# Hybrid decoder step: the last heads' states in other buffers, and head 7's state products inside the output projection

**Trace summary.** One profiled execution on the slowest core, in us unless ns is written; L12 is line 12 of the kernel. 1 busy time (PEld: TensorE's weight loads), 2 busy tenths in 40 slices (PEclk: granted clock), 3 DMA queues, 4 the chain that ended last, 5 costly groups with the idle time before them and its releaser, 6 DMA issues.

```text
span 1487.0 us, 23079 instructions
## 1 busy us (share of the span) xinstructions
PE 1459.3 (98%) x8482; PEld 1295.0 (87%) x8482; DVE 1148.7 (77%) x1308; ACT 934.9 (63%) x978; POOL 86.1 (6%) x97
## 2 busy tenths in 40 slices
PE   9999999999999989999999999999999999999997
PEld 8899889999999979989888888888888888888885
DVE  5766677554555697777888988988889888898987
ACT  5344555334333765463867878778687787877875
POOL 1023110000000100210300000000000000000011
PEclk9999999999999999999999999999999999999999
DMA  8587825997455623442999999999999999999994
GB/s 232 143 123 146 142 79 174 283 295 215 117 155 156 199 85 116 146 141 68 397 409 409 409 363 394 361 399 393 358 394 372 393 392 360 389 381 384 397 338 163
DMA packets 213732, 404.05 MB, mean 272 GB/s; under 512 B 13487, under 2 KB 130507, under 8 KB 213534
## 3 DMA queue, kind: packets, MB, share of 16 engines
q1 hardware_dynamic: 203120, 373.62, 72.1%
q0 software_dynamic: 6320, 22.21, 5.1%
q10 hardware_dynamic: 4222, 7.26, 1.3%
HBM read 372.76 MB, written 30.28 MB: 271 GB/s over the span
## 4 chain that ended last, share of the span: by engine, by line
PE 87%; DVE 8%; ACT 2%; issue 1%; POOL 1%; DMA 1%; ACTq 0%; DVEq 0%; POOLq 0%
PE bank L534 26%; PE bank L536 25%; PE bank L535 25%; PE bank L1233 1%; DVE dense_lo L1975 1%; PE bank L831 1%; PE bank L775 1%; POOL expert_rows L2778 1%; PE bank L714 1%; PE bank L1047 1%; PE bank L761 1%; DVE w_lo L2476 1%; DMA expert_rows<-arena,IDX 1%; ACT dense_hi L1461 1%; DVE arena L2115 0%
## 5 line engine op out<-in xcount | busy, mean ns | idle before, releaser
L2476 DVE TENSOR_TENSOR w_lo<-arena,w_hi 128x2048 fp32r<-128x2048 f32 (+1 forms) x280 | 596.5, 2165 | 76.8 <-ACT w_hi L1816 75.6
L1816 ACT ACTIVATE w_hi<-arena 128x2048 fp32r<-128x2048 f32 (+1 forms) x280 | 501.8, 1820 | 116.1 <-PE bank L536 105.6
L534 PE MATMUL bank<-w_hi,xg_hi 128*128 128x512 f32 x704 | 275.7, 392 | 0.9 <-DVE w_lo L2476 0.7
L536 PE MATMUL bank<-w_hi,xg_lo 128*128 128x512 f32 x704 | 274.2, 389 | 0.0
L535 PE MATMUL bank<-w_lo,xg_hi 128*128 128x512 f32 x704 | 274.2, 389 | 0.0
L1975 DVE TENSOR_TENSOR dense_lo<-ring,dense_hi 128x2048 fp32r<-128x2048 f32 (+1 forms) x77 | 165.5, 2149 | 125.2 <-ACT dense_hi L1461 125.2
L1461 ACT ACTIVATE dense_hi<-ring 128x2048 fp32r<-128x2048 f32 (+1 forms) x78 | 140.5, 1802 | 136.4 <-PE bank L536 106.8
L534 PEld LDWEIGHTS bank<-w_hi,xg_hi 128*128 128x128 f32 x704 | 132.2, 188 | 31.2 <-issue 3.1
L536 PEld LDWEIGHTS bank<-w_hi,xg_lo 128*128 128x128 f32 x704 | 132.2, 188 | 27.5
L535 PEld LDWEIGHTS bank<-w_lo,xg_hi 128*128 128x128 f32 x704 | 132.3, 188 | 26.9
L534 PE MATMUL bank<-h_hi,dense_hi 128*128 128x320 f32 x448 | 142.8, 319 | 2.4 <-DVE h_lo_a L2045 1.3
(11 more groups left out here) (473 smaller groups left out, 2349.7 us busy)
## 6 DMA issues: line engine op xcount, KB each, us to landing
arena<-in_w_moe_down SPq DMA_DIRECT2D x176, 512.0 KB, 6.8
arena<-in_w_moe_gate SPq DMA_DIRECT2D x128, 512.0 KB, 7.3
arena<-in_w_moe_up SPq DMA_DIRECT2D x128, 512.0 KB, 7.2
arena<-in_w_moe_gate SPq DMA_DIRECT2D x64, 384.0 KB, 4.3
arena<-in_w_moe_up SPq DMA_DIRECT2D x64, 384.0 KB, 5.3
ring<-in_w_in_ab SPq DMA_DIRECT2D x32, 512.0 KB, 8.9
ring<-in_w_in_c SPq DMA_DIRECT2D x32, 512.0 KB, 4.7
expert_rows<-ZERO SPq DMA_DIRECT2D x12, 1024.0 KB, 7.5
```

Source lines behind the costliest of these rows:

```text
L534: mm(out, left[0], right[0], start=start, stop=False)
L536: return mm(out, left[1], right[0], start=False, stop=stop)
L1816: fn(WH[SLOT_OF[p]][:, 0:unit_size(p)], STAGE[:, s, 0:unit_size(p)], ACT.Copy).then_inc(S("unit_hi"), 1)
L2476: v.tensor_tensor(WL[w][:, 0:n], STAGE[:, s, 0:n], WH[w][:, 0:n].bitcast(F32), ALU.subtract).then_inc(S("unit_split"), 1)
```

**Timings so far.**

- median of 3 executions: 1488.48 us (1486.31 to 1491.12)
- the profiled execution, its span: 1488.8 us, 1487.0 us
- TensorE busy, share of the span: 1459.3 us, 98%
- VectorE: 1148.7 us, 77%
- ScalarE: 934.9 us, 63%
- GpSimd: 86.1 us, 6%
- mean granted TensorE clock: 0.996 of full speed
- chain that ended last: TensorE 87%, VectorE 8%, ScalarE 2%

**Computes.**

```
def _hgrn2(q, k, log_f, v, S):
    ...
        A = jnp.cumsum(fc, axis=2)
        inter = jnp.einsum('bhtk,bhkv->bhtv', qc * jnp.exp(A), S)
        ...
        intra = jnp.einsum('bhts,bhsv->bhtv', s, vc)
        A_end = A[:, :, -1:, :]
        S_new = jnp.exp(A_end[:, :, 0, :])[..., None] * S + jnp.einsum('bhsk,bhsv->bhkv', kc * jnp.exp(A_end - A), vc)
        return S_new, inter + intra
...
    o, s_new = _hgrn2(q, k, log_f, v, hg_s.astype(f32))
    o = _head_norm(o, hg_gn, False) * jax.nn.silu(gp.astype(f32))
    return jnp.einsum('ble,ed->bld', o.astype(h.dtype), w_out), s_new
```

**Change tried.**

- Heads 6 and 7 of both layers change buffers: head 6 goes to the fourth (behind head 3), head 7 to the third (behind head 2). Before, head 6 came behind head 2, and head 7 behind head 4.
- GpSimd waits for a store right after it has issued it and loads the buffer's next state at once, where one follows, instead of at the next head's `state` step. The waits on the fourth buffer's stores count two for each layer.
- The end of the list of layer 1 is put in another order: `thin7` ahead of `sq6`, `out7 sq7` ahead of `gate4`, `gate6` ahead of `mixc4`, and the last `wl` (VectorE's split of a projection weight) and `state7` behind `h6 h7`.
- TensorE computes head 7's state products inside the projection, behind the products of head 5 and before those of head 6. They take banks of ScalarE's ring, and VectorE waits until the head's prompt state has been taken out.
- The rings of the tail begin at another bank.

```diff
--- before.py
+++ after.py
@@ -39,7 +39,7 @@
 DSTAGE = 2
 DSPLIT = 2
 NST = 3
-STATE_SLOT = (0, 1, 2, 3, 0, 1, 2, 0)
+STATE_SLOT = (0, 1, 2, 3, 0, 1, 3, 2)
 STATE_AFTER = {u: STATE_SLOT[u + 1:].index(STATE_SLOT[u]) + u + 1 for u in range(8) if STATE_SLOT[u] in STATE_SLOT[u + 1:]}
 CH = 1024
 CHW = [1024, 1024, 768]
@@ -79,8 +79,8 @@
     lb2 db3 state0 turn1 v7 xb3 lb3 sq0 v8 thin2 wh pb3 out1 wl v9 turn2 db4 out2 thin3 sq1 db5 xb4 lb4 state1 v10 state2
     pb4 db6 xb5 g0 lb5 turn3 sq2 xb6 wh v11 pb5 out3 wh wl pb6 sq3 lb6 wl g1 db7 xb7 g2 pb7 g3 lb7 end1 state3
     xend1 wh g4 lb8 kend1 wl g5 turn4 thin4 turn5 thin5 silug0 out4 wh sq4 gate0 wl g6 along out5 sq5 gate1 thin6 state4 varc0 rootc0
-    turn6 gate2 gate3 state5 turn7 g7 along out6 sq6 silug1 silug2 mixc0 mixc1 mixc2 mixc3 state6 thin7 h0 h1 h2 h3 gate4
-    gate5 mixc4 mixc5 out7 sq7 gate6 h4 h5 varc1 rootc1 gate7 state7 wh wl mixc6 mixc7 h6 h7
+    turn6 gate2 gate3 state5 turn7 g7 along out6 thin7 sq6 silug1 silug2 mixc0 mixc1 mixc2 mixc3 state6 h0 h1 h2 h3 out7 sq7 gate4
+    gate5 gate6 mixc4 mixc5 h4 h5 varc1 rootc1 gate7 wh mixc6 mixc7 h6 h7 wl state7
 """.split()]
 
 CONST = {}
@@ -251,6 +251,7 @@
         EM = region(25072, 2, NT)
         ROW = region(25712, 3, NT)
         HEADS = ((0, 1, 2, 3, 4, 5), (6, 7))
+        LAST_STATE = (1, KD - 1)
         SQH = {"hn0": [region(NT * u, NT) for u in range(KD)],
                "hn1": [region(5120 + NT * u, NT) for u in range(KD)]}
         ROT = region(13824, H4, NT)
@@ -444,7 +445,7 @@
 
 
 
-        rings = {"act": (0, 4), "dve": (4, 4), "tail_act": (0, 3), "tail_dve": (3, 5)}
+        rings = {"act": (0, 4, 0), "dve": (4, 4, 0), "tail_act": (0, 3, 1), "tail_dve": (3, 5, 2)}
         filled = {kind: S(f"filled_for_{kind}") for kind in rings}
         emptied = {kind: S(f"emptied_by_{kind}") for kind in rings}
         count = {kind: 0 for kind in rings}
@@ -454,8 +455,8 @@
         halves_used = []
 
         def bank_of(kind, n):
-            first, size = rings[kind]
-            return banks[first + n % size]
+            first, size, begin = rings[kind]
+            return banks[first + (n + begin) % size]
 
         def after_fill(eng, name):
 
@@ -823,15 +824,16 @@
                 after_empty(pe, ("kn", layer, u))
                 kn = KN[:, u % 2]
                 pe.wait_ge(S(f"vx{layer}"), u + 1)
+                kind = "act" if (layer, u) == LAST_STATE else "dve"
                 for g in range(2):
-                    b = open_bank("dve")
+                    b = open_bank(kind)
                     rows_g = slice(g * SMP // 2, (g + 1) * SMP // 2)
                     for h in range(2):
                         at = slice(2 * h, 2 * h + 2)
                         ins = mm(b[:, h * 256:(h + 1) * 256].rearrange("p (b v) -> p b v", v=DH), kn[rows_g, 2, :],
                                  VX[rows_g, at, :], start=True, stop=True)
                         if h == 1:
-                            close_bank("dve", ins, ("ss", layer, u, g))
+                            close_bank(kind, ins, ("ss", layer, u, g))
                         yield
 
 
@@ -962,6 +964,10 @@
                     if kind == "oc" and n == len(HEADS[0]) - 1:
                         for u in HEADS[1]:
                             head_scale(heads, u)
+                    if kind == "oc" and k == HEADS[1][0]:
+                        state_prompt(*LAST_STATE)
+                        for _ in state_samples(*LAST_STATE):
+                            pass
                     if kind == "oab" and k == AB_HIGH[-1]:
                         for u in HEADS[1]:
                             head_scale(heads, u)
@@ -1095,7 +1101,7 @@
                     piece_along(outputs(1, u, PH[:, u, :], lambda: pe.wait_ge(S("chunks_parted"), u // 4 + 1), to_token))
                 elif name == "thin":
                     thin_rows(u)
-                elif name == "state":
+                elif name == "state" and (1, u) != LAST_STATE:
                     after_empty(pe, (("V", 1, u // 4), u % 4 // 2, 2))
                     state_prompt(1, u)
                     piece_along(state_samples(1, u))
@@ -1340,7 +1346,7 @@
             for n in range(NDENSE):
                 load_dense(n)
                 if n == place[("ffn", 1, 0)]:
-                    sp.wait_ge(S(f"state_out_{NST}"), 16)
+                    sp.wait_ge(S(f"state_out_{NST}"), 16 * STATE_SLOT.count(NST))
                     sp.dma_start(cst[:, NLATE:], A["cst"][:, NLATE:]).then_inc(S("tables_in"), 16)
                 piece = n - place[("ffn", 2, 0)]
                 if 0 <= piece < NZERO:
@@ -1946,7 +1952,7 @@
             def take(name):
                 after_fill(dve, name)
                 kind, n = ticket[name]
-                assert kind in ("dve", "tail_dve") or "scale" in name
+                assert kind in ("dve", "tail_dve") or "scale" in name or name[:3] == ("ss", *LAST_STATE)
                 held["kind"] = kind
                 return bank_of(kind, n)
 
@@ -2108,6 +2114,8 @@
             def new_states(layer, u, scale):
                 slot = state_tile(layer, u)
                 dve.wait_ge(S(f"state_in_{STATE_SLOT[u]}"), 16 * state_turn(layer, u))
+                if (layer, u) == LAST_STATE:
+                    after_empty(dve, ("sp", layer, u))
                 for g in range(2):
                     b = take(("ss", layer, u, g))
                     for s in range(4):
@@ -2459,7 +2467,7 @@
                                            op0=ALU.mult, op1=ALU.mult).then_inc(S("gated1"), 1)
             after_fill(dve, ("lv", 1, 0))
             v.memset(ONE[SMP:P, 2, :], 0.0)
-            dve.wait_ge(S(f"state_out_{NST}"), 16 * 2)
+            dve.wait_ge(S(f"state_out_{NST}"), 16 * 2 * STATE_SLOT.count(NST))
             projected_out("oc", "n3", 8, U_R)
             v.memset(LG[:, :, :], 0.0)
             free(v.tensor_copy(LGT, take("logit_rows")[:, 0:NT]))
@@ -2744,11 +2752,11 @@
                         after_empty(pool, (("V", 0, 1), (u - H4) // 2, 2))
                     spread(0, u)
                 elif name == "state":
-                    if u - 1 in STATE_AFTER:
-                        pool.wait_ge(S(f"state_out_{STATE_SLOT[u - 1]}"), 16 * stored[STATE_SLOT[u - 1]])
-                        load_state(0, STATE_AFTER[u - 1])
                     store_state(0, u)
                     stored[STATE_SLOT[u]] += 1
+                    if u in STATE_AFTER:
+                        pool.wait_ge(S(f"state_out_{STATE_SLOT[u]}"), 16 * stored[STATE_SLOT[u]])
+                        load_state(0, STATE_AFTER[u])
             after_fill(pool, ("fd", KD - 1))
             g.memset(WRT[:, :, :], 0.0).then_inc(S("router_zero"), 1)
             pool.wait_ge(S("router_zero"), 1)
@@ -2763,11 +2771,11 @@
                         after_empty(pool, (("V", 1, u // 4), u % 4 // 2, 2))
                     spread(1, u)
                 elif name == "state":
-                    if u - 1 in STATE_AFTER:
-                        pool.wait_ge(S(f"state_out_{STATE_SLOT[u - 1]}"), 16 * stored[STATE_SLOT[u - 1]])
-                        load_state(1, STATE_AFTER[u - 1])
                     store_state(1, u)
                     stored[STATE_SLOT[u]] += 1
+                    if u in STATE_AFTER:
+                        pool.wait_ge(S(f"state_out_{STATE_SLOT[u]}"), 16 * stored[STATE_SLOT[u]])
+                        load_state(1, STATE_AFTER[u])
 
             pool.wait_ge(S("rows_written"), 16 * NZERO)
             pool.wait_ge(S("rows_known"), 1)
```

**Predicted.** TensorE was taken to set the time at the end of layer 1's mixer; its waits of 0.74, 0.63 and 0.55 us sum to 1.9 us, 1.7 counted, taking 1488.5 us to 1486.8 us, range 1484.0 to 1489.8.

**Outcome.** Run time stayed within half a per cent, up by 0.17%.

The changed kernel took 1490.09 us (median of 20 executions, 1487.99 to 1494.07) against 1488.07 us for the kernel before. The ratio is 1.0017, with a 95% interval of 1.0009 to 1.0025: slower by some 2 to 2.5 us, where a gain of 1.7 us was forecast. The profiled execution took 1490.45 us with a span of 1488.7 us. TensorE was busy for 1458.7 us, less than before (1459.3 us): it waited more.

The account below looks back on a forecast made before the run.

Parts of the forecast that it names:

- only TensorE's waits there can be won: End of layer 1's mixer, 664 to 712 us: TensorE sets the time, so only its three waits, 1.9 us, can be gained.
- The strongest way to the slower side: Late weight splits at layer 1's projection, or layer 0's keys delayed by GpSimd's queue, give 1490 us; slower had chance 0.05.
- The term of 0.74 us: Head 7's thin product at 669.44 us waits for its state, loaded late; the earlier load removes the 0.74 us.
- The term of 0.55 us: Projection at 682.92 us waits 0.55 us for head 6's low part; reordered VectorE work and head 7's state products remove it.
- The term of 0.63 us: Variance product at 673.64 us waits 0.63 us for ScalarE's square of head 7; two head scalings between should remove it.
- GpSimd's blocked queue, held to be free: Earlier store waits block GpSimd's queue some four microseconds each, but nothing of TensorE's seems to wait for that.

**Why the prediction was wrong.**

The changed kernel took 1490.09 us against 1488.07 us, ratio 1.0017 (1.0009 to 1.0025), where 1486.8 us was forecast.

**Main cause.** The diff also begins the PSUM rings of the kernel's tail at other banks, and these rings come into use at layer 0's output projection, 430 us before the end of layer 1's mixer, where the prediction counted. There the projection's first two tiles moved from banks 3 and 4 to banks 5 and 6, which head 7's sample products of layer 0 still held until VectorE had updated that head's state. TensorE stood 2.10 us, and its granted clock fell to 0.50 and stayed there for the next 5.6 us of products. Matched instruction by instruction, TensorE lost 3.9 us there. The pause and the fall of the clock appear in both profiled executions with the rotated banks there, and in none of the four without. With the old banks for these eight tiles and all else as changed, the kernel took 1486.14 us, 0.9994 of the kernel before (0.9984 to 1.0004). With the rotated banks put alone into the kernel before, it took 1490.88 us, 1.0025 of it (1.0011 to 1.0039). Both directions agree.

**The step that failed: "only TensorE's waits there can be won", and nothing elsewhere lost.** The prediction added up the three waits at the end of layer 1's mixer to 1.9 us. Its sum has no term for the rotated rings, a line of the diff that moves the banks from layer 0's projection on: it put them at nothing without a reason, and they cost 3.9 us. A rotation of a ring changes nothing inside that ring; it matters where the ring takes over from another division of the same banks, and the prediction did not ask who held its first banks there. The strongest way to the slower side that the prediction named was late weight splits at the end of layer 1, or layer 0's keys delayed by GpSimd's blocked queue. The split did come 3.7 us later, but TensorE waited for neither, and the slower time given for it, 1490 us, was met for another reason, by luck.

**The term of 0.74 us (head 7's thin product waits for its state) was right.** The load went from 664 to 625 us and the wait is gone.

**The term of 0.55 us (the projection waits for head 6) was right.** Head 7's state products fill the place and the wait is gone.

**The term of 0.63 us (the variances wait for the square of head 7) had the wrong sign.** It became 1.14 us. The prediction took TensorE's order for the engines' order. In the step list the thin step of head 7 now stood ahead of the square of head 6, and ScalarE, which follows the same list, sat 2.50 us for a thin product that TensorE reached only behind the rest of a dense tile. With that step moved behind the two gate activations that follow, the wait went. The local sum is thus 0.74 + 0.55 - 0.51 = 0.8 us, and TensorE's start of head 6's products, relative to its instructions at 646 us, did gain 0.83 us.

**GpSimd's blocked queue, held to be free, was not free, but nearly even.** Waiting for each store at once shifts its spreads of the values. In the kernel before, head 3's spread at 616.38 us ran beside three VectorE products that took 1.81 us instead of 0.97, and TensorE waited for what followed; the change moves it away, and TensorE gains 0.8 us at 621 us. Head 4's spread moves from 641.56 to 647.90 us and now stretches a VectorE product from 0.42 to 1.62 us, and TensorE loses 0.95 us. In layer 0 a spread moved by a store's wait ran beside a weight split at 117.47 us, which took 2.90 us instead of 2.28, and TensorE waited 0.91 us for it instead of 0.28; with the same queue order in layer 0 and the old banks, three other profiled executions show 0.28 us. With head 4's spread put ahead of the wait for the store, the VectorE product took 0.42 us again and the wait was gone.

**What stays open.** How much of the loss is the pause and how much the clock differs between executions: behind the same pause the products ran slow for 5.7 us in one profiled execution and for 3.4 us in another, and no run shows what decides it. The gains below a microsecond are read from the traces; only with the old banks, the earlier spread and the later thin step together, 1484.60 us and 0.9986 (0.9975 to 0.9997), does the interval of the time exclude no change.

**What to carry to other kernels.**

When a diff rotates or resizes a ring of buffers, look for the place where that ring takes over from another use of the same memory, however far from the change, and ask who still holds the first buffers there. Moving a step in a list that several engines walk moves it for all of them: check the engine that is not meant. And where TensorE bounds the kernel, price a pause with what the clock may do behind it, here 2.1 us of pause and 1.3 to 2.5 us of slow products.

**What the runs showed of the hardware.**

The granted clock fell to 0.50, the level of 1.2 GHz, with a single pause of 2.10 us: 0.9 us into the pause in the changed kernel, and 1.2 us behind its end where the rotated banks stood alone in the kernel before. Yet a pause of 2.15 us at 1464 us, in the profiled execution with the old banks and the earlier spread, was followed by full clock, and so were pauses of 1.1 us at 621 us in the kernel before and at 676 us in the changed one. A pause of 1.6 us near 536 us, in all six profiled executions, was followed by a clock of 0.50 in one of them alone. In the kernel before the clock was 0.50 from 710.4 to 713.6 us, though the timeline shows no pause of TensorE between 683 and 710 us. Near 100 us, behind a wait of 0.6 us, the granted clock was 0.55 in the profiled execution of the kernel before and 1.00 in that of the changed kernel, with the same work.

A VectorE product of two SBUF operands took 1.62 us instead of 0.42 while GpSimd ran a product of 1.06 us that reads SBUF, and GpSimd's was not longer than elsewhere. At 206.90 us in the kernel before it was the other way: a VectorE split of two SBUF operands that had begun 0.4 us earlier kept its 2.28 us, and the same GpSimd product took 2.78 us. A predicated copy of VectorE with a PSUM operand, beside the same GpSimd work at 641.94 us in the kernel before, took its usual 0.73 us. The Trainium skill ("SBUF — State Buffer", section "Who interferes with whom") says that a VectorE instruction with two SBUF inputs contends with a GpSimd instruction that reads SBUF, and that one with at most one SBUF input, outside the 2-port perf modes, does not. These three cases agree.
